# Starting both feed-forward parts block by block of tokens

### What does this kernel compute?

```python
# first block, D_FF = 5632
x = x + rmsnorm(mix, post_mix_g[l])            # mix = concatenate(attention) @ w_out[l]
h = rmsnorm(x, pre_ffn_g[l])
u = causal_dwconv(h @ w_up[l], conv_w[l], conv_b[l])
gate, val = jnp.split(u, 2, axis=-1)
y = (jax.nn.gelu(gate, approximate=True) * val) @ w_down[l]
x = x + rmsnorm(y, post_ffn_g[l])
...
# second block, D_FF_2 = 8192
x = x + g_a * (jnp.concatenate([attn, pool], axis=-1) @ w_out[layer])
hm = modulate(rms_norm(x, norm_mlp_w[layer]), sh_m, sc_m)      # h * (1 + scale) + shift
x = x + g_m * squared_relu_mlp(hm, w_mlp_up[layer], w_mlp_down[layer])
```

### Which lines change?

The helper `begin` goes on all three engines, and the two starts are written out. In the first part, units 0 and 1 are turned, scaled and split for the first block of tokens and then for the second, each piece into a bank of its own, and steps 0 and 1 are multiplied in four halves (`half_step`). VectorE makes the high part of the first piece itself. The units 2 to 7 are then turned one by one, each ahead of the step before it, and VectorE writes their rows, low parts and the low parts of the weights in turn. In the second part only unit 0 is treated by blocks (the first block by ScalarE and VectorE, the second by VectorE alone); the other units are turned one ahead and then in pairs behind steps 0, 1 and 2. The filler transposes go from 16 to 2 and 8, and from 27 to 9 and 8. The lines of the old helpers are left out.

```diff
--- before.py
+++ after.py
@@ -255,6 +255,7 @@
     squared, mean_ready, root_ready, rstd_ready = sem("squared"), sem("mean_ready"), sem("root_ready"), sem("rstd_ready")
     xn_act, xn_dve, prep_turned, tmp_act, tmp_dve, prep_hi, h_ready = (
         sem("xn_act"), sem("xn_dve"), sem("prep_turned"), sem("tmp_act"), sem("tmp_dve"), sem("prep_hi"), sem("h_ready"))
+    half_rows, half_turned, half_hi, half_ready = sem("half_rows"), sem("half_turned"), sem("half_hi"), sem("half_ready")
     x_new, crossed, block_done = sem("x_new"), sem("crossed"), sem("block_done")
     vchain = sem("vchain")
     row_full, x_again, ctx_in, tab1_in, tab2_in, pool_in, final_in = (
@@ -779,32 +780,27 @@
                 squares(g, lambda b: x[:, b, g * N:g * N + N])
             return take
 
-        def begin(s, high, scale=lambda q: None):
...
-        begin(2 * FIRST_LOAD["up1a"], lambda q: high("up1", q, gains[:, PRE_FFN:], h_hi))
+        def up1_high_half(q, b):
+
+            for k in (2 * q, 2 * q + 1):
+                ins = act.activation(h_hi[:, k, b * P:b * P + P], bank(2 * b + q)[:, P * (k - 2 * q):P * (k - 2 * q) + P], ACT.Copy,
+                                     scale=gains[:, PRE_FFN + k:PRE_FFN + k + 1])
+            return ins
+
+        def up1_high(q):
+            high("up1", q, gains[:, PRE_FFN:], h_hi)
+
+        s0 = 2 * FIRST_LOAD["up1a"]
+        act.wait_ge(half_turned, 1)
+        up1_high_half(1, 0).then_inc(half_hi, 1)
+        act.wait_ge(prep_turned, TURNED["up1"] + 2)
+        up1_high_half(0, 1).then_inc(prep_hi, 1)
+        up1_high_half(1, 1).then_inc(prep_hi, 1)
+        hi(s0 + 2)
+        for q in range(2, 7):
+            up1_high(q)
+            hi(s0 + q + 1)
+        up1_high(7)
 
 
         def up_evac(c, e, d, func):
@@ -1060,7 +1056,30 @@
             act.wait_ge(x_new, X_NEW["out2"] + 3 + b + 1)
             square(x[:, b, 3 * N:4 * N], sq[:, b, 3:4])
             block_root("up2", b)
-        begin(2 * FIRST_LOAD["mlp2"], lambda q: high_shifted("up2", q, comb, adac[:, 3, :], h_hi))
+        def up2_high(q):
+            high_shifted("up2", q, comb, adac[:, 3, :], h_hi)
+
+        s0 = 2 * FIRST_LOAD["mlp2"]
+        act.wait_ge(half_turned, 2)
+        for k in range(2):
+            ins = act.activation(conv[:, k, 0:P], bank(0)[:, P * k:P * k + P], ACT.Identity,
+                                 scale=comb[:, k:k + 1], bias=adac[:, 3, k:k + 1])
+        ins.then_inc(tmp_act, 1)
+        act.wait_ge(tmp_act, SHIFTED["up2"] + 1)
+        act.activation(h_hi[:, 0:2, 0:P], conv[:, 0:2, 0:P], ACT.Copy).then_inc(prep_hi, 1)
+        up2_high(1)
+        hi(s0 + 2)
+        up2_high(2)
+        up2_high(3)
+        hi(s0 + 3)
+        up2_high(4)
+        up2_high(5)
+        hi(s0 + 4)
+        up2_high(6)
+        hi(s0 + 5)
+        up2_high(7)
+        hi(s0 + 6)
+        hi(s0 + 7)
 
 
         s0, u0 = 2 * FIRST_LOAD["mlp2"], UP0["mlp2"]
@@ -1428,49 +1447,53 @@
                 ins = residual_block(q, b, z)
             ins.then_inc(x_new, 1)
 
-        def first_rows(q):
-
-            residual(q, blocks=(1,) if q < 3 else (0, 1))
-            if q == 2:
-                weighed(3, 1)
-                dve.wait_ge(bank_evac, FIRST_EVAC["up1a"])
+        def up1_low_half(q, b):
+
+            for k in (2 * q, 2 * q + 1):
+                ins = dve.scalar_tensor_tensor(out=h_lo[:, k, b * P:b * P + P], in0=bank(2 * b + q)[:, P * (k - 2 * q):P * (k - 2 * q) + P],
+                                               scalar=gains[:, PRE_FFN + k:PRE_FFN + k + 1],
+                                               in1=h_hi[:, k, b * P:b * P + P].bitcast(F32), op0=ALU.mult, op1=ALU.subtract)
+            return ins
+
+        def up1_low(q):
+            low("up1", q, gains[:, PRE_FFN:], h_hi, h_lo)
 
         dve.wait_ge(squared, SQUARED["y1"] - 1)
         weighed(3, 0)
         dve.wait_ge(x_again, 16)
         block_recip("y1", 0, rstd)
         dve.wait_ge(bank_evac, FIRST_EVAC["up1a"] - 2)
+        residual_block(0, 0)
+        residual_block(1, 0).then_inc(half_rows, 1)
+        residual_block(2, 0)
+        dve.wait_ge(half_turned, 1)
+        for k in range(2):
+            ins = dve.tensor_scalar(h_hi[:, k, 0:P], T[:, 0, P * k:P * k + P], gains[:, PRE_FFN + k:PRE_FFN + k + 1], None, ALU.mult)
+        link(ins)
+        up1_low_half(0, 0).then_inc(half_ready, 1)
+        block_recip("y1", 1, rstd)
         for q in range(3):
-            residual_block(q, 0)
-        block_recip("y1", 1, rstd)
-
-        def begin(s, rows, low):
...
-        begin(2 * FIRST_LOAD["up1a"], first_rows, lambda q: low("up1", q, gains[:, PRE_FFN:], h_hi, h_lo))
-
+            residual(q, blocks=(1,))
+        dve.wait_ge(half_hi, 1)
+        up1_low_half(1, 0).then_inc(half_ready, 1)
+        for q in range(2):
+            dve.wait_ge(prep_hi, PREP["up1"] + q + 1)
+            up1_low_half(q, 1).then_inc(h_ready, 1)
+        s0 = 2 * FIRST_LOAD["up1a"]
+        lo(s0 + 2)
+        residual(3)
+        up1_low(2)
+        residual(4)
+        up1_low(3)
+        lo(s0 + 3)
+        weighed(3, 1)
+        dve.wait_ge(bank_evac, FIRST_EVAC["up1a"])
+        for q in range(5, 8):
+            residual(q)
+            up1_low(q - 1)
+            lo(s0 + q - 1)
+        up1_low(7)
+        lo(s0 + 7)
 
         TILE_AT = {1: (4,), 2: (1, 5), 3: (1, 4, 6), 4: (1, 3, 5, 7), 6: (0, 1, 3, 4, 6, 7)}
 
@@ -1844,12 +1867,53 @@
                 ins = dve.tensor_scalar(y[:, b, cols], x[:, b, cols], rstdx[:, b:b + 1], None, ALU.mult)
             return ins
 
+        def up2_rows(q):
+            normed(q, (1,) if q < 3 else (0, 1)).then_inc(xn_dve, 1)
+
+        def up2_low(q):
+            low_shifted("up2", q, h_hi, h_lo)
+
+        def up2_low_half(b):
+
+            cols = slice(b * P, b * P + P)
+            return dve.tensor_tensor(h_lo[:, 0:2, cols], conv[:, 0:2, cols], h_hi[:, 0:2, cols].bitcast(F32), ALU.subtract)
+
+        s0 = 2 * FIRST_LOAD["mlp2"]
         block_recip("up2", 0, rstdx)
-        for q in range(3):
-            normed(q, (0,))
+        normed(0, (0,)).then_inc(half_rows, 1)
+        normed(1, (0,))
+        normed(2, (0,))
         block_recip("up2", 1, rstdx)
-        begin(2 * FIRST_LOAD["mlp2"], lambda q: normed(q, (1,) if q < 3 else (0, 1)).then_inc(xn_dve, 1),
-              lambda q: low_shifted("up2", q, h_hi, h_lo))
+        up2_rows(0)
+        up2_rows(1)
+        dve.wait_ge(prep_hi, PREP["up2"] + 1)
+        up2_low_half(0)
+        dve.wait_ge(prep_turned, TURNED["up2"] + 1)
+        for k in range(2):
+            ins = dve.tensor_scalar(conv[:, k, P:2 * P], bank(3)[:, P * k:P * k + P], comb[:, k:k + 1],
+                                    adac[:, 3, k:k + 1], ALU.mult, ALU.add)
+        link(ins)
+        link(dve.tensor_copy(h_hi[:, 0:2, P:2 * P], conv[:, 0:2, P:2 * P]))
+        up2_low_half(1).then_inc(h_ready, 1)
+        up2_rows(2)
+        up2_rows(3)
+        up2_low(1)
+        lo(s0 + 2)
+        up2_rows(4)
+        up2_low(2)
+        up2_rows(5)
+        up2_low(3)
+        lo(s0 + 3)
+        up2_rows(6)
+        up2_low(4)
+        up2_rows(7)
+        up2_low(5)
+        lo(s0 + 4)
+        up2_low(6)
+        lo(s0 + 5)
+        up2_low(7)
+        lo(s0 + 6)
+        lo(s0 + 7)
 
 
         def post2(e, u, c, de, du):
@@ -2017,15 +2081,21 @@
             for q in range(first, last):
                 turn(name, src, q)
 
-        def begin(name, src, first_steps):
...
+        def turn_block(src, b, kts, bank_):
+
+            for n, kt in enumerate(kts):
+                mm = pe.transpose(bank(bank_)[:, P * n:P * n + P], src[:, b, kt * P:kt * P + P], ident)
+            return mm
+
+        def half_step(s, k, b):
+
+            for j in range(STEPK):
+                wh, wl = w_hi[:, (s + k) % 4, j, :], w_lo[:, (s + k) % 4, j, :]
+                ah, al = (t[:, STEPK * k + j, b * P:b * P + P] for t in (h_hi, h_lo))
+                pe.matmul(G[:, b, :], ah, wh, start=k == 0 and j == 0, stop=False)
+                pe.matmul(G[:, b, :], ah, wl, start=False, stop=False)
+                mm = pe.matmul(G[:, b, :], al, wh, start=False, stop=False)
+            return mm
 
         def last_steps(s, acts, kt, ready, n=2, banks=G):
 
@@ -2210,9 +2280,29 @@
 
             if g == "a":
                 pe.wait_ge(bank_evac, e0 - 2)
-                keep_busy(16, 0)
-                begin("up1", x, lambda k: steps(s0, k, k + 1, 0, H, r))
-                up_pair(s0, e0, u0, 0, 0, 0, begun=3)
+                keep_busy(2, 0)
+                pe.wait_ge(half_rows, 1)
+                turn_block(x, 0, (0, 1), 0)
+                turn_block(x, 0, (2, 3), 1).then_inc(half_turned, 1)
+                keep_busy(8, 0)
+                pe.wait_ge(hi_ready, s0 + 2)
+                pe.wait_ge(lo_ready, s0 + 2)
+                pe.wait_ge(half_ready, 1)
+                half_step(s0, 0, 0)
+                pe.wait_ge(x_new, X_NEW["up1"] + 2)
+                turn_block(x, 1, (0, 1), 2)
```

(34 more changed lines are left out.)

### Where does the old version spend its time?

How to read it: one execution, slowest core, us unless ns; L and a number is a source line. 1 busy time by engine, 2 the same in 40 slices (tenths; PEclk the granted TensorE clock), 3 DMA queues, 4 the chain that set the end, 5 groups by cost and what they waited for, 6 DMA issues and landing times.

```text
span 2125.7 us, 33148 instructions
## 1 busy us (share of the span) xinstructions
PE 2093.7 (98%) x10453; PEld 1748.1 (82%) x10453; DVE 1552.0 (73%) x2201; ACT 1092.9 (51%) x1499; POOL 120.3 (6%) x223
## 2 busy tenths in 40 slices
PE   8999999999999999999999999999999999999998
PEld 6788888888888888888888877888888888888886
DVE  5988889888988888768787555567556646655766
ACT  5545754655444554345587466464434434443444
POOL 1100000000001000100000000010000000000000
PEclk9999999999999999999999999999999999999999
DMA  9988177888899788887756542657767766766763
GB/s 358 302 286 272 50 257 248 276 272 285 271 309 300 262 280 296 297 259 246 259 177 196 183 139 100 193 178 249 211 192 237 221 195 219 236 193 214 228 209 109
DMA packets 281314, 492.35 MB, mean 232 GB/s; under 512 B 26385, under 2 KB 118801, under 8 KB 279633
## 3 DMA queue, kind: packets, MB, share of 16 engines
q1 hardware_dynamic: 250624, 373.52, 54.0%
q0 software_dynamic: 30256, 116.84, 16.9%
q10 hardware_dynamic: 288, 0.11, 0.0%
HBM read 488.24 MB, written 2.13 MB: 231 GB/s over the span
## 4 chain that ended last, share of the span: by engine, by line
PE 95%; ACT 1%; DMA 1%; SPq 1%; DVE 1%; issue 0%; ACTq 0%; DVEq 0%
PE G L1960 21%; PE G L1962 21%; PE G L1961 21%; PE G L1973 6%; PE T L1973 6%; PE G L1979 3%; PE T L1979 3%; PE T L1961 3%; PE T L1962 3%; PE T L1960 3%; PE T L2126 1%; PE T L2190 1%; PE T L2339 1%; PE T L2012 1%; PE G L2321 1%; DMA raw<-in_w_in 1%
## 5 line engine op out<-in xcount | busy, mean ns | idle before, releaser
L1125 DVE TENSOR_TENSOR w_lo<-raw,w_hi 128x1024 fp32r<-128x1024 f32 (+1 forms) x704 | 850.5, 1218 | 445.9 <-ACT w_hi L589 443.8
L589 ACT ACTIVATE w_hi<-raw 128x1024 fp32r<-128x1024 f32 (+1 forms) x704 | 741.0, 1055 | 802.8 <-PE G L1962 510.0
L1960 PE MATMUL G<-w_hi,h_both 128*128 128x512 f32 (+1 forms) x1144 | 447.3, 391 | 11.2 <-ACT w_hi L589 5.8
L1962 PE MATMUL G<-w_hi,h_both 128*128 128x512 f32 (+1 forms) x1144 | 443.5, 388 | 0.0
L1961 PE MATMUL G<-w_lo,h_both 128*128 128x512 f32 (+1 forms) x1144 | 443.1, 387 | 0.0
L1960 PE MATMUL G<-w_hi,a_hi 128*128 128x512 f32 x880 | 344.6, 392 | 1.1 <-ACT pooled L1043 0.7
L1962 PE MATMUL G<-w_hi,a_lo 128*128 128x512 f32 x880 | 342.8, 389 | 0.0
L1961 PE MATMUL G<-w_lo,a_hi 128*128 128x512 f32 x880 | 342.7, 389 | 0.0
L1960 PEld LDWEIGHTS G<-w_hi,h_both 128*128 128x128 f32 x1144 | 215.4, 188 | 57.3 <-issue 9.6
L1962 PEld LDWEIGHTS G<-w_hi,h_both 128*128 128x128 f32 x1144 | 215.2, 188 | 44.0
L1961 PEld LDWEIGHTS G<-w_lo,h_both 128*128 128x128 f32 x1144 | 215.3, 188 | 42.0
(11 more groups left out here) (294 smaller groups left out, 2041.4 us busy)
## 6 DMA issues: line engine op xcount, KB each, us to landing
ada_w<-in_w_ada_turned POOLq DMA_DIRECT2D x192, 512.0 KB, 5.7
raw<-in_w_up SPq DMA_DIRECT2D x352, 256.0 KB, 4.8
raw<-in_w_mlp_up SPq DMA_DIRECT2D x256, 256.0 KB, 2.9
raw<-in_w_mlp_down SPq DMA_DIRECT2D x256, 256.0 KB, 3.3
raw<-in_w_in SPq DMA_DIRECT2D x224, 256.0 KB, 4.0
raw<-in_w_down SPq DMA_DIRECT2D x176, 256.0 KB, 4.8
raw<-in_w_out SPq DMA_DIRECT2D x128, 256.0 KB, 3.5
raw<-in_w_in SPq DMA_DIRECT2D x16, 136.0 KB, 3.5
```

What stands on the lines that cost most here:

```text
L589: act.activation(w_hi[:, s % 4, :, 0:width], raw[:, s % 8, :, 0:width], ACT.Copy).then_inc(hi_ready, 1)
L1125: dve.tensor_tensor(w_lo[:, s % 4, :, 0:width], raw[:, s % 8, :, 0:width], w_hi[:, s % 4, :, 0:width].bitcast(F32), ALU.subtract).then_inc ...
L1960: pe.matmul(out, ah, wh, start=f, stop=False)
L1962: mm = pe.matmul(out, al, wh, start=False, stop=l)
```

### What were the times without the change?

| what | before |
|---|---|
| median of three runs | 2129.66 us |
| profiled execution, its own time | 2127.35 us |
| its span in the trace | 2125.7 us |
| TensorE matmul busy (PE) | 2093.7 us (98%) |
| VectorE busy (DVE) | 1552.0 us (73%) |
| ScalarE busy (ACT) | 1092.9 us (51%) |
| share of PE in the chain that ended last | 95% |
| granted TensorE clock | 0.998 |

### Faster or slower?

The kernel needs nearly the same time, 0.18% more.

The kernel became slower: 2133.61 us (median of 20 runs, 2131.54 to 2135.44) against 2129.62 us (20 runs, 2126.97 to 2132.66), a ratio of 1.0018 with a 95% interval of 1.0012 to 1.0024. The forecast was 2128.6 us, between 2126.0 and 2131.2.

The account below looks back on a forecast made before the run. TensorE, busy for 98% of the span, was taken to bound the kernel. Nothing net from the first part and 1.0 us from the second gave about 1 us off 2129.66: 2128.6 us, between 2126.0 and 2131.2.

Parts of the forecast that it names:

- Net: nothing: First part: the eight steps end 1 us earlier, mostly given back by the first turn of results; at best 1 us gained.
- the gain's return: First part: unit 7's high part and ScalarE's squares and weight steps delay the PSUM copy to 391.5 to 392, from 388.22.
- The forecast's sum: Whole kernel: nothing net from the first part plus 1.0 us from the second, about 1 us of 2129.66.
- VectorE's longer chain: First part: delays the PSUM copy 4 us more; with 1 us from second-part units, about 2134.5 us; slower by over 0.2%: 0.04.
- the forecast's main line: First part: copy out of PSUM at 391.5 to 392, turns needing it near 392.9 against 392.82.
- The second part: Second part's start: first product near 1407.0, 1.5 us earlier; later paired turns cost about half a microsecond, leaving 1.0 us.

### Why was the prediction wrong?

The main cause first. The change made the kernel slower by 4.0 us (2133.61 against 2129.62) because it put VectorE behind in the first feed-forward part. There VectorE also runs products for the second block's modulation; they read two 512 KB buffers, and each buffer's refill is issued only when a product has freed it. In the kernel before, two such products ran 23.4 and 26.2 us after the last product of the stage before; with the change they ran 4.0 and 3.6 us later. The refills landed later, and also took 1.1 and 1.2 us longer (7.8 and 8.0 us against 6.7 and 6.8). VectorE waited 3.21 and 1.25 us for them (1.32 and 1.52 before), and it keeps its order: the low part of step 11's weights and the convolution taps stand behind these products. TensorE stood idle for 3.29 us ahead of step 11, and the second turn of results (the transposes of a finished chunk of columns, a point in TensorE's order) came 5.72 us late in the profiled executions, which differ by 5.27 us. With those two products put late in the kernel before, and nothing else of the change, the kernel took 2132.61 us against 2129.51: that alone makes a loss of the same kind, though not a measure of its size, since there they ran 6.7 and 5.4 us later and their refills were shorter. With them put ahead in the changed kernel it took 2131.14 us: by the medians about 2.5 of the 4.0 us came back.

1. *The step that failed is the sum's "Net: nothing" for the first part.* The forecast said that the eight steps would end 1 us earlier, that ScalarE's squares, which move behind the last unit, would delay the copy out of PSUM, and that the first turn of results would start where it did. Its times for the copy and the turn were right: counted from the last product of the stage before, the copy starts at 33.08 us with the change and 29.95 before (the forecast 391.5 to 392 is 33.2 to 33.7), and the first turn at 34.40 and 34.55 us. Its account of the gain's return was not: the first product came 2.44 us earlier, but the eight steps took 26.4 us instead of 24.2 (361.72 to 388.11, 363.20 to 387.38), with 28 transposes of units behind the first product instead of 20 and short waits for the later units, and ended only 0.23 us earlier. So nearly all was lost before the copy, and the late copy cost next to nothing: steps 8 and 9 keep TensorE busy until it ends. That the net came out at nothing there is in part luck. And the account ended there, where the loss begins. VectorE writes the low weights of step 8, behind unit 7 and behind ScalarE's high weights, at 26.25 us instead of 22.30 (385.48 - 359.23 and 380.57 - 358.27), and the products stand behind those. The forecast's sum had no term for these products and their refills at all.

2. *The forecast named VectorE's longer chain as the way to a loss, but at the wrong place.* It put 4 us on the copy out of PSUM. The copy came when the forecast's main line had put it; the delay went through VectorE's own order, to step 11 and the taps. That this branch's 2134.5 us lies near the 2133.61 measured is luck of the number. The measured 0.18% lies inside the 0.2% to which the forecast gave a chance of 0.91, but above its range, which ended at 2131.2 us.

3. *Where VectorE's lateness comes from, and why it isn't made up.* VectorE was busy for 84% of this stretch in the kernel before. From the last product of the stage before to the taps, these windows of the changed kernel and the kernel before give its busy time:

```profile
359.23:404.00 44.77, 40.55 (x192) 32.33 (x191) 35.13 (x65) 29.90 (x58) 2.50 (x5) 0.95 0.55 171
```

```profile
358.27:398.29 40.02, 38.76 (x199) 32.39 (x198) 33.48 (x59) 29.41 (x56) 2.51 (x5) 1.00 0.61 193
```

   Columns: stretch, us, then busy us and instructions of TensorE, its weight loads, VectorE, ScalarE and GpSimd, the granted clock, the DMA share, GB/s. VectorE has 1.65 us more to do (35.13 against 33.48), in 65 instructions instead of 59. It now makes the first piece's high part itself (0.61 us), and a piece of half the columns isn't half as long: a pair of low parts of 128 columns took 0.61 us, a pair of 256 columns 0.88. The Trainium skill, in "VectorE: DVE Perf Modes", section "The TRN2 errata — SBUF-src ops pay a fixed extra latency per instruction", says that the small operand suffers most from a fixed cost. These instructions read one operand from PSUM and one from SBUF, and the trace agrees in kind. The other 3.1 us of the 4.75 are waits: 2.1 us of them come ahead of the first of the two products, where VectorE waits for the units, and 1.0 behind it, where it waits for the refills. With the products moved behind the taps, the taps came 1.0 us earlier than before, but the products had to be made up, and the third turn of results was 5.6 us late all the same; that kernel took 2133.29 us. So moving the products back didn't remove the loss, and moving them ahead removed part of it.

4. *The clock is an effect, and costs about 1 us at most.* Between 400.0 and 406.5 us of the changed kernel the granted clock is 0.50, the lower level of 1.2 GHz, with products 0.43 us apart; ahead of it TensorE had stood idle for 3.29 us. The Trainium skill, in "TensorE: Matmul & The Clock Gate", section "HAM oscillation — how this bites in real kernels", tells of matmuls that restart at the low clock after waits for data, and this trace agrees. But fillers in that idle time, which kept the clock up in the profiled run, brought nothing that shows: 2133.92 us (VectorE was also 1.1 us later in that profile, which may hide as much). TensorE then waited for high weights that ScalarE writes behind the gelu, and the gelu waits for VectorE's taps. In the runs that put the products or the squares ahead, or fillers into the idle time, the second turn of results is late by what the taps are late, within 0.1 us, with the clock up; with the two products late in the kernel before the same holds (3.74 and 3.77 us), though the clock was 0.50 for 3.4 us there. Only in the changed kernel's own trace is it 0.97 us more (5.72 - 4.75), and that is the most that can be put on the clock there. That share is argued, not shown.

5. *The second part was right in kind.* The forecast said that the first product would come 1.5 us earlier and that 1.0 us would be left of it. Counted from the last product of the stage before, it came 1.20 us earlier (6.16 against 7.36 us), and 0.67 us was left at the fifth step. With the second part's start alone the kernel took 2128.00 us against 2129.51, ratio 0.9992 (0.9983 to 1.0001), which is not clear of no change. In the two profiled executions, 5.72 us lost and 0.67 won make 5.05 us, against 5.27 us between them; the changed one was also 0.96 us behind when the first part began (359.23 against 358.27) and made up some 0.7 us after that fifth step.

6. *What stays open.* With the two products ahead, the taps are still 2.3 us late. ScalarE's late squares had a part in it: they delay the root of the mean square and with it the third product, and the fifth waits 1.79 us for the refill of the third's buffer. With the squares moved into ScalarE's earlier waits as well, the root came 1.8 us earlier and the third product started where it does in the kernel before (31.48 us against 31.43). But the kernel took 2131.61 us, no less, because the next two refills took 8.0 and 7.5 us and VectorE waited 2.37 and 1.50 us for them. So the refills' own time holds the rest. Why it differs from refill to refill isn't shown: with the products ahead alone a refill took 5.5 us while the DMA engines were 100% busy, and with the squares early one took 8.0 us while they were 88% busy. No run changed what else the DMA engines carried, and none put the two products late by just what the change did.

### What carries over to other kernels?

When an engine's early work moves, follow its whole order to the next point where another engine waits for it, not only the hand-over that the change was about. Here that point, TensorE's step 11, lay 41.5 us behind the last product of the stage before, and the late engine is one that the page shows 73% busy. Work that only fills time, with two buffers that are refilled on demand, can turn into a wait for everything behind it in the same order when it starts late; look for a place where its buffers are freed early. Here that gave back more than half of the loss, not all. And removing the idle time that a profile shows on the bounding engine may only uncover the next wait of the same late engine: compare how late each engine is, at two or three marks, before pricing a gap.

### What did the runs show of the hardware?

- In the changed kernel the granted clock fell to 0.50 during an idle time of TensorE of 3.29 us (0.50 from 400.0 to 406.5 us), although the longest wait listed for its products in the 36 us before, back to the first product of the part, had been 0.24 us. In the kernel before with two products late it stayed at 1.00 through an idle time of 2.17 us and for 1.35 us of products behind it (399.25 to 400.60), and was 0.50 only then (400.70 to 404.10). Behind the 1.68 us of the changed kernel with two products ahead it stayed at 1.00.
- A fall of the clock can cost next to nothing: in the kernel before with two products late, 3.4 us at half speed left the second turn of results late by 3.74 us, no more than the 3.77 us of VectorE's taps, because TensorE filled time that it would have waited in.
- A refill of 512 KB took 4.2 to 8.0 us from the end of the product that freed the buffer to the start of the next one there, where that one waited for it: 6.7 and 6.8 us in the kernel before (383.00 to 389.70, 385.72 to 392.52), 7.8 and 8.0 with the change (387.90 to 395.69, 390.24 to 398.24), 4.2 and 5.1 in the kernel before with two products late (390.16 to 394.31, 391.60 to 396.72). The busy share of the DMA engines in these stretches doesn't order them: 97 and 87%, 90 and 88%, 65 and 65%, but in the changed kernel with two products ahead one took 5.5 us (394.40 to 399.92) at 100%. The page gives a median of 5.7 us from issue to landing over the whole kernel. The issue itself is part of the time: with the change, GpSimd issued at 388.58 us, 0.68 us behind the product.
